# Rounded weight blocks kept from the ring, instead of whole matrices cast from DRAM to DRAM

## The diff under test

The blocks q, u, c, k, v, b, up 0 to 7 and down 0 to 7 of the first group are all loaded from the float32 weights by Pool's queue, rounded on the way, straight into their ring slots. When such a block has landed, SyncE stores the slot as it stands to a scratch in DRAM, 8 KB for each partition. Later uses load that copy. A slot is given free when its block is used and, if it was one to be kept, when its store has landed. The 10 DRAM-to-DRAM casts are gone. The folded w_out is written in the same layout (pieces of 1 KB where they were 2 KB), so its blocks too are read with 8 KB for each partition.

```diff
     def block(self, key, last_use):
+        n = len(self.blocks)
+        cast = key[0] == "ada" or key[0] in "quckvb" and key[1] == 0 or key[0] in ("up", "dn") and key[1] == 0
+        kept = cast and key[0] != "ada"
...
+        self.landed.append(sum(self.cast[m] == cast for m in range(n % 3, n + 1, 3)))
+        self.stored.append(sum(self.kept[m] for m in range(n % 3, n + 1, 3)))
...
-    win_b = dscr("win_b", [D, PROJ], BF16)
-    wout_b = dscr("wout_b", [3, D, D], BF16)
+    wscr = dscr("wscr", [22, 128, 4096], BF16)
+    wout_b = dscr("wout_b", [3, 2, 128, 4096], BF16)
-    wup_b = dscr("wup_b", [D, DFF], BF16)
-    wdn_b = dscr("wdn_b", [DFF, D], BF16)
...
+    def slot_free(e, n):
+        old = plan.blocks[n - 3][1]
...
+            written(e, old)
+        if plan.kept[n - 3]:
+            e.wait_ge(d_st[n % 3], 16 * plan.stored[n - 3])
...
-                e.dma_start(out=wout_b[s_, c * 128:(c + 1) * 128, :], in_=wob[s_][c]).then_inc(d_wob[s_], 16)
+                e.dma_start(out=wout_b[s_, :, :, c * 512:(c + 1) * 512].rearrange("h p n -> p h n"),
+                            in_=wob[s_][c].rearrange("p (h n) -> p h n", h=2)).then_inc(d_wob[s_], 16)
...
     def pool_program(e):
+        def first_block(key):
+            n = plan.block_of[key]
+            slot_free(e, n)
+            e.dma_start(out=wring[:, n % 3, :, :], in_=weight_source(key).rearrange(
                 "(c p) n -> p c n", p=128)).then_inc(d_wa[n % 3], 16)
...
                         e.tensor_tensor(aT[:, f, 0:B.W], r, r, ALU.mult).then_inc(s_aT, 1)
+                        if it == 1 and f % 4 == 3:
+                            first_block(("up", 0, f // 4 + 3) if f < 20 else ("dn", 0, 0, f // 4 - 5))
...
-            if it == 0:
-                for half in range(2):
-                    cast(wdn_b, w_down, half * 512, 512, d_cdn[half])
...
             if B is not None:
+                if it == 1:
+                    first_block(("dn", 0, 0, 3))
+                    for oc in range(3):
+                        first_block(("dn", 0, 1, oc))
                 x2_sums(B, 0)
+                if it == 1:
+                    first_block(("dn", 0, 1, 3))
                 x2_sums(B, 1)
...
-                for name in "quckvb":
-                    cast(win_b, w_in, in_col[name], 512, d_cin[name])
...
-                if it == -1:
-                    for half in range(2):
-                        cast(wup_b, w_up, half * 2048, 2048, d_cup[half])
+            if it == 0:
+                for b in range(3):
+                    first_block(("up", 0, b))
...
     def sp_program(e):
+        def block(key):
+            n = plan.block_of[key]
+            slot = wring[:, n % 3, :, :].rearrange("p c n -> p (c n)")
+            if plan.kept[n]:
+                e.wait_ge(d_wa[n % 3], 16 * plan.landed[n])
+                e.dma_start(out=copy_of(key), in_=slot).then_inc(d_st[n % 3], 16)
+                return
+            slot_free(e, n)
+            if key[0] != "o":
+                first = plan.block_of[(key[0], 0) + key[2:]]
+                e.wait_ge(d_st[first % 3], 16 * plan.stored[first])
+            e.dma_start(out=slot, in_=copy_of(key)).then_inc(d_w[n % 3], 16)
```

More of the change, by code:

```diff
@@ L23 @@
 GW = 512
-CAST_BLOCKS = 22
 PAIR_FILL = 14
@@ L96, in __init__ @@
         self.blocks, self.block_of = [], {}
+        self.cast, self.kept, self.landed, self.stored = [], [], [], []
         self.order = {}
@@ L195, in block @@
     def block(self, key, last_use):
-        self.block_of[key] = len(self.blocks)
+        n = len(self.blocks)
+        cast = key[0] == "ada" or key[0] in "quckvb" and key[1] == 0 or key[0] in ("up", "dn") and key[1] == 0
+        kept = cast and key[0] != "ada"
+        self.block_of[key] = n
         self.blocks.append((key, last_use))
+        self.cast.append(cast)
+        self.kept.append(kept)
+        self.landed.append(sum(self.cast[m] == cast for m in range(n % 3, n + 1, 3)))
+        self.stored.append(sum(self.kept[m] for m in range(n % 3, n + 1, 3)))
 def build_program(cfg):
@@ L268, in build_program @@
     plan = Plan(groups, PT)
+    kept_keys = [key for (key, last), kept in zip(plan.blocks, plan.kept) if kept]
     c0_ = 3 * ATT + NH
@@ L382, in build_program @@
     d_col, d_wfl, d_brow = sem("rows_in"), sem("wfl_in"), [sem("brow_in%d" % i) for i in range(2)]
-    d_cin = {name: sem("win_cast_" + name) for name in "quckvb"}
-    d_cup, d_cdn = [sem("wup_cast%d" % i) for i in range(2)], [sem("wdn_cast%d" % i) for i in range(2)]
+    d_st = [sem("wring_out%d" % i) for i in range(3)]
     d_wa = [sem("ada_in%d" % i) for i in range(3)]
@@ L489, in block_in, with weight_source, copy_of @@
         n = plan.block_of[key]
-        if n < CAST_BLOCKS:
-            e.wait_ge(d_wa[n % 3], 16 * (n // 3 + 1))
-        else:
-            e.wait_ge(d_w[n % 3], 16 * ((n - CAST_BLOCKS) // 3 + 1))
-        return n % 3
+        e.wait_ge((d_wa if plan.cast[n] else d_w)[n % 3], 16 * plan.landed[n])
+        return n % 3
+    def slot_free(e, n):
+        old = plan.blocks[n - 3][1]
+        if old[0] == "dnr":
+            if old[3] < 3:
+                e.wait_ge(s_dnr, 6 * old[1] + 3 * old[2] + old[3] + 1)
+            else:
+                written(e, ("dn", old[1], old[2], groups[old[1]].ntl - 1))
+        else:
+            written(e, old)
+        if plan.kept[n - 3]:
+            e.wait_ge(d_st[n % 3], 16 * plan.stored[n - 3])
+    def weight_source(key):
+        if key[0] == "up":
+            return w_up[:, key[2] * 512:(key[2] + 1) * 512]
+        if key[0] == "dn":
+            return w_down[key[3] * 1024:(key[3] + 1) * 1024, key[2] * 512:(key[2] + 1) * 512]
+        return w_in[:, in_col[key[0]]:in_col[key[0]] + 512]
+    def copy_of(key):
+        if key[0] == "o":
+            return wout_b[groups[key[1]].si, key[2]]
+        first = (key[0], 0) + key[2:]
+        return wscr[sorted(plan.block_of[k] for k in kept_keys).index(plan.block_of[first])]
     def step_out(e, a):
@@ L1143, in pool_program @@
     def pool_program(e):
-        def cast(dst, src, c0, n, sem_):
-            e.dma_start(out=dst[:, c0:c0 + n], in_=src[:, c0:c0 + n]).then_inc(sem_, 16)
         def x2_sums(B, half):
@@ L1206, in pool_program @@
         for name in "quckv":
-            first_block(name)
+            first_block((name, 0))
         e.wait_ge(s_misc, 5)
@@ L1277, in pool_program @@
             if it == -1:
-                first_block("b")
+                first_block(("b", 0))
                 for c in range(8):
                     e.dma_start(out=wo32[c], in_=w_out[c * 128:(c + 1) * 128, :]).then_inc(d_wo, 16)
-                for name in "quckvb":
-                    cast(win_b, w_in, in_col[name], 512, d_cin[name])
             final_shifted((1, 2, 3))
@@ L1308, in rows_in @@
             e.dma_start(out=vrow[r:r + n, :], in_=src).then_inc(d_vrow, 16)
-        def block(key, src):
+        def block(key):
             n = plan.block_of[key]
[L1312 to L1320, removed]
+            slot = wring[:, n % 3, :, :].rearrange("p c n -> p (c n)")
[8 more added lines that the diff above has]
+            e.dma_start(out=slot, in_=copy_of(key)).then_inc(d_w[n % 3], 16)
         def load_x(it, C, tl):
@@ L1378, in sp_program @@
                 for b in range(8):
-                    if it == 1 and b % 4 == 0:
-                        e.wait_ge(d_cup[b // 4], 16)
-                    block(("up", it - 1, b), wup_b[:, b * 512:(b + 1) * 512])
+                    block(("up", it - 1, b))
                     if b == 1 and A is not None and A.last:
@@ L1390, in dn @@
                 if B is not None:
-                    if it == 1 and oc == 0:
-                        e.wait_ge(d_cdn[half], 16)
-                    block(("dn", it - 1, half, oc), wdn_b[oc * 1024:(oc + 1) * 1024, half * 512:(half + 1) * 512])
+                    block(("dn", it - 1, half, oc))
             def x_tiles(tiles):
@@ L1416, in in_block @@
             def in_block(name):
[L1417 to L1421, removed]
+                block((name, C.idx))
             if C is not None:
@@ L1452, in out_blocks @@
                     e.wait_ge(d_wob[A.si], 16 * 8)
-                    block(("o", it, 0), wout_b[A.si, :, 0:512])
-                    block(("o", it, 1), wout_b[A.si, :, 512:1024])
+                    block(("o", it, 0))
+                    block(("o", it, 1))
             if C is None:
@@ L1471, in sp_program @@
         nt = ntl0[NG]
+        for i in range(3):
+            e.wait_ge(d_st[i], 16 * max(plan.stored[i::3]))
         e.wait_ge(d_k, 16 * nt)
```

## What the kernel has to compute

```python
def run_layer(x, c, ...):        # D_MODEL 1024, SEQ 4096, D_FF 4096, 8 heads x 64, 512 conv channels
    sh1, sc1, gt1, sh2, sc2, gt2 = jnp.split(jax.nn.silu(c) @ w_ada + b_ada, 6, axis=-1)
    h = modulate(rmsnorm(x, g1), sh1, sc1)
    q, k, v, logf, bg, u = mix_inputs(h, w_in, b_f)        # one projection, 3080 columns
    att = attend(q, k, v, logf)                            # forgetting attention, causal
    cv, conv_state = short_conv(u, conv_prev, w_conv)      # width 3
    merged = jnp.concatenate([rmsnorm(att, g_att), rmsnorm(bg * cv, g_conv)], axis=-1)
    x = x + gt1[:, None, :] * (merged @ w_out)
    h = modulate(rmsnorm(x, g2), sh2, sc2)
    x = x + gt2[:, None, :] * (jnp.square(jax.nn.relu(h @ w_up)) @ w_down)
    return x, k, v, logf, conv_state
```

## The kernel as it stood

| | |
|---|---|
| time, median of 3 runs | 4525.86 us (4524.7 to 4593.27) |
| profiled execution | 4515.84 us, span of its slowest core 4514.3 us |
| busy, share of the span | PE 88%, POOL 41%, ACT 38%, DVE 34% |
| PE waiting for `wring<-win_b`, whole span / after 700 us | 166.8 us / 47.9 us |
| PE waiting for `wring<-wout_b` / `wring<-wdn_b` | 23.6 us / 12.0 us |
| the 16 w_ada and w_adaf blocks, PE from first to last matmul | 16.0 to 123.5 us |
| iteration 0, first transposes to end of block b on PE | 258.3 to 475.7 us |
| iteration 1, first transposes to end of block b on PE | 633.0 to 709.6 us |
| DRAM-to-DRAM casts, MB each (of the result) and us to landing | w_in 6 x 1, 73.4; w_up 2 x 4, 169.5; w_down 2 x 4, 242.6 |

### Its profile

One profiled execution on the slowest core, in us unless ns is written; L12 is line 12 of the kernel. 1 busy time (PEld: TensorE's weight loads), 2 busy tenths in 40 slices (PEclk: granted clock), 3 DMA queues, 4 the chain that ended last, 5 costly groups with the idle time before them and its releaser, 6 DMA issues.

```text
span 4514.3 us, 74722 instructions; the slowest of 8 cores (4466.0 to 4514.3 us)
## 1 busy us (share of the span) xinstructions
PE 3973.9 (88%) x23205; PEld 1702.1 (38%) x23205; DVE 1547.5 (34%) x2574; ACT 1698.8 (38%) x2723; POOL 1862.6 (41%) x2674
## 2 busy tenths in 40 slices
PE   4724898999999999989689789999999999998988
PEld 1311343434343343433334344444443434343333
DVE  1311534343324242331422343534252424223232
ACT  0210324253535446365022232434354453735610
POOL 1400635353434536345143434545444452634524
PEclk8756799999999999999789799999999999999999
DMA  9999573535344351533644765544443526144143
GB/s 163 160 145 158 122 209 121 184 113 169 121 143 138 103 178 58 189 82 78 184 125 139 241 192 155 156 154 151 143 150 114 167 83 207 48 145 127 57 149 122
DMA packets 547890, 637.02 MB, mean 141 GB/s; under 512 B 33744, under 2 KB 486420, under 8 KB 547516
## 3 DMA queue, kind: packets, MB, share of 16 engines
q1 hardware_dynamic: 470544, 537.51, 39.1%
q0 software_dynamic: 45776, 54.55, 9.3%
q10 hardware_dynamic: 31200, 40.19, 2.6%
HBM read 608.66 MB, written 96.94 MB: 156 GB/s over the span
## 4 chain that ended last, share of the span: by engine, by line
PE 72%; DMA 11%; issue 5%; ACT 5%; POOL 3%; DVE 3%; another core or an unknown queue 2%; SPq 0%; POOLq 0%; DVEq 0%; ACTq 0%
PE ps L517 69%; DMA wring<-win_b 4%; DMA wring<-wout_b 2%; ACT xpr L797 1%; PE ps L599 1%; DMA wring<-w_ada 1%; ACT h0r L758 1%; DVE xpr L926 1%; POOL xpr L1171 1%; DMA wring<-w_in 1%; DMA wring<-wdn_b 1%; DMA wring<-w_adaf 1%; DMA xpr<-xp 1%; POOL xraw L1152 1%
## 5 line engine op out<-in xcount | busy, mean ns | idle before, releaser
L517 PE MATMUL ps<-hT,wring 128*128 128x512 bf16 (+1 forms) x6528 | 1503.3, 375 | 216.9 <-DMA wring<-win_b 147.6
L797 ACT ACTIVATE xpr<-ps 128x1024 bf16<-128x1024 f32 (+4 forms) x1284 | 1057.9, 873 | 815.5 <-PE ps L517 813.1
L517 PEld LDWEIGHTS ps<-hT,wring 128*128 128x128 bf16 x6528 | 567.6, 99 | 997.9 <-issue 478.1
L517 PE MATMUL ps<-wring,u 128*128 128x512 bf16 x4160 | 918.0, 382 | 13.6 <-DMA wring<-wdn_b 12.0
L1238 POOL TENSOR_TENSOR u<-tmpr 128x512 bf16<-128x512 bf16 (+1 forms) x544 | 551.0, 1017 | 428.1 <-DVE tmpr L934 424.9
L934 DVE TENSOR_SCALAR tmpr<-ps 128x512 bf16<-128x512 f32 (+1 forms) x544 | 354.7, 658 | 1086.8 <-PE ps L517 1081.6
L1160 POOL TENSOR_TENSOR Vs<-rawV,kfac 128x128 bf16<-128x128 bf16 x1284 | 518.4, 416 | 254.5 <-PE ps L517 247.7
L517 PEld LDWEIGHTS ps<-wring,u 128*128 128x128 bf16 x4160 | 405.3, 98 | 505.8 <-issue 43.7
L1152 POOL TENSOR_TENSOR xraw<-xraw,tmpr 128x512 f32<-128x512 f32 x130 | 162.8, 1281 | 842.9 <-DVE tmpr L886 842.3
L517 PE MATMUL ps<-xpr,Vs 128*64 128x512 bf16 (+4 forms) x2568 | 462.2, 361 | 28.5 <-POOL Vs L1160 11.8
L517 PE MATMUL ps<-xpr,kfacB 128*64 128x512 bf16 (+4 forms) x2568 | 444.6, 350 | 0.0
(11 more groups left out here) (122 smaller groups left out, 2706.5 us busy)
## 6 DMA issues: line engine op xcount, KB each, us to landing
wring<-wup_b SPq DMA_DIRECT2D x136, 1024.0 KB, 5.6
wring<-wdn_b SPq DMA_DIRECT2D x136, 1024.0 KB, 5.9
wring<-win_b SPq DMA_DIRECT2D x96, 1024.0 KB, 7.7
wring<-wout_b SPq DMA_DIRECT2D x34, 1024.0 KB, 12.8
xpr<-xp SPq DMA_DIRECT2D x64, 512.0 KB, 6.3
xpr<-xp SPq DMA_DIRECT2D x128, 256.0 KB, 6.6
yp<-xraw SPq DMA_DIRECT2D x64, 512.0 KB, 5.8
kp<-u ACTq DMA_DIRECT2D x64, 256.0 KB, 6.6
```

The costliest lines, as they stand in the source:

```text
L517: return e.matmul(out, lhsT=lhsT, rhs=rhs, start=start, stop=stop, skip_group_check=True)
L797: e.activation(Pr[0:TWk, a % 4, :, c0:W], psum[0:TWk, b:b + 2, c0:W], AF.Exp, scale=ATT_SCALE).then_inc(s_P, 1)
```

## Measured

The edit saved 2.6% of the run time.

The changed kernel takes 4403.97 us at its best, against 4524.7 us for the kernel before; the ratio is 0.9735, with a 95% interval of 0.9707 to 0.9764. Some executions of either kernel were disturbed and are left out of the ratio, which is why it does not follow from plain medians. A second comparison, on another occasion, gave 0.9751 (0.9734 to 0.9768). The profiled span is 4402.4 us on its slowest core, core 1. The kernel is about 110 to 120 us faster.

A forecast was written before the change was run, and what follows sets the result against it. TensorE was taken to set the end over most of the span, except from 220 to 440 us, where DMA engines were full; 120 + 8 - 30 + 12 = 110 us gained gives 4416 us, range 4380 to 4458.

The forecast's parts named there:

- the forecast's reason: From 220 to 440 us, DRAM-to-DRAM casts of w_in, w_up and w_down fill the DMA engines while TensorE stands for input-projection blocks.
- 20 of the 140 us of this stage: First transposes to end of block b, iteration 0: up to 140 us excess, 20 given back for traffic still sharing engines.
- The term of 120 us: Gain of 120 us from first transposes to the end of block b in iteration 0, as the casts go away.
- The 8 us for the x tiles: The 36.30 us wait for x tiles ahead of that stage shrinks by perhaps 8 us.
- The loss in the first group's MLP: First group's up and down blocks, now float32 from the Pool queue, land in 16.0 instead of 5.6 us: 30 us lost.
- The three parts that the forecast named: First three blocks asked for about 8 us late; down-projection ring at its limit and x tiles behind landings, 22 us more.
- the pace of the down projection: Each block costs about 7.2 us of load and 5.6 us of store against 12 us of matmuls; ring at its limit.
- 22 for this and the x tiles: 22 us lost in the down projection, its ring at the limit and x tiles waiting in SyncE's order behind landings.
- The 12 us for the layout: After 700 us, 12 of the 48 us that TensorE waits for win_b are gained from whole 8 KB lines per partition.
- The forecast's route: Later in the kernel, whole 8 KB lines per partition may shorten a block's landing; 12 us taken.
- The way to the other side: First group's down blocks arrive one by one, nothing overlapped, 346 against some 190 us: 156 us lost, 4540 us; slower 0.04.

## Looking back

### Why the prediction was right in its time, and which steps were not

The forecast was 4416 us, a gain of 110 us as the sum 120 + 8 - 30 + 12. The best measured time is 4403.97 us, with a ratio of 0.9735, and 0.9751 when it was run again. The time was met; three of the four terms were not. The first measured 27 us more than forecast, the second nothing in place of 8, the third a loss 24 us larger. The misses cancel, so that the sum came out near is in part luck.

**The main cause of the gain is the traffic of the DRAM-to-DRAM casts, which is gone from the stage of iteration 0.** That stage is the input projection of the second group, between 258 and 476 us in the kernel before. From its first transposes to the end of its last block, b, it fell from 214.2 to 67.3 us (mean of eight cores). Before, the DMA share there was 1.00 to 1.01 on every core, and TensorE waited 100.6 us for w_in's blocks on one of them. Three runs show it. The changed kernel with no casts, but with its copies written and read in rows of 1 KB in place of 8 KB for each partition, kept the stage at 68.2 us. With the casts of w_up and w_down put back it took 133.5 us, though every block of w_in still came from its own stored copy. With w_in's casts alone put back it took 79.0 us. So the forecast's reason holds, that bytes filling the engines held TensorE, and the larger part of them was w_up's and w_down's, which nothing in the stage waited for by name. The traffic left the stage and not the kernel: a core's DMA engines moved 637.02 MB before and 637.05 MB after. The first reads of w_up and w_down, and the stores that keep them, now fall in the next iteration, which TensorE fills with work: 89.69 of 110 us from 330 to 440 us, with the DMA share at 1.00.

**The forecast gave back 20 of the 140 us of this stage; none came back.** Stores, folded output weights and x tiles do still share the engines, but with the DMA share at 0.50 they delay nothing. The term of 120 us measured 147. A part of it is the clock: for the matmuls of this stage TensorE was busy 80 us at a granted clock of 0.65 before and 64 us at 0.95 after, on one core.

**The 8 us for the x tiles were no gain.** The wait for them did fall, from 36.4 to 14.4 us, but the attention before it ended 22.2 us later. With the six stores of w_in's blocks gone (and w_in cast as before), that first stretch took 219.2 us again in place of 242.7. The forecast had counted those stores in the stage of iteration 0; the trace has SyncE issue them from 137 to 200 us, inside the first projection, where Pool stood 29.18 us for one of them before it could load the next block.

**The loss in the first group's MLP was put at 30 us and is 54** (148.3 to 202.2 us). The three parts that the forecast named are there: on one core 7.5 us for the first up block, asked for too late; 34.1 us for down blocks against 3.0 before; 6.7 us for x tiles behind the landings. The step that failed is the pace of the down projection. The forecast set 7.2 us of load and 5.6 us of store for each block against 12 us of matmuls, and so saw a ring just at its limit. The transfers came near their 12.8 us: TensorE started one down block after another every 13.8 us, from the first to the seventh. But its matmuls take 7.0 us a block (55.9 us for the eight in the kernel before). By the forecast's own 12.8 us that is a shortfall of 5.8 us for each of eight blocks, 46 us, where it had put 22 for this and the x tiles. On that core the down projection took 110 us after and 61 us before.

A part of these 49 us is the clock, which the forecast left out. TensorE stops before seven of the eight blocks, and its granted clock is 0.83 from 440 to 550 us: the eight blocks take 69.0 us of matmuls where they took 55.9 before, 13 us more.

The ring of three slots, through which all blocks pass, is held up by the stores and by the float32 loads both. Without the stores of the down blocks the waits for them fell from 34.1 to 15.6 us on that core (in the mean of eight cores from 31.8 or 35.0, in the two profiles of the changed kernel, to 18.6), and this stretch from 200.0 to 179.7 us. So the stores make about half of the wait and some 20 of the 54 us; what is left goes with the pace of the float32 loads. A down block's median landing was 25.8 us with the stores, 20.3 us without them and 17.2 us with the stores in pieces of 1 KB, against 16.0 us for a w_ada block in the kernel before.

**The 12 us for the layout, copies read as 8 KB for each partition, measured 13 in the rest of the kernel** (3871.8 to 3858.5 us). That is close, though not all of it need be the layout: the kernel before with the layout alone, and all its casts, took 3862.4 us there, 9 us less than without. With the layout undone in the changed kernel the rest took 3885.6 us, 27 us longer than after; this copy had its rows of 1 KB at another pitch than the matrices before, so how the 27 us and the 13 us go together stays open. TensorE's waits for blocks of the ring after 700 us, in the mean of eight cores, were 60.8 us before, 49.4 and 46.2 us in the two profiles after, 49.9 us with the layout alone and 73.9 us with it undone. The forecast's route, a shorter landing, is there: with the layout alone a block of w_up landed in 5.1 us in place of 5.6, of w_down in 5.2 in place of 5.9, of w_in in 7.0 in place of 7.7.

**The way to the other side did not open.** It had each down load wait for a store with nothing overlapped, 156 us. TensorE waited 34.1 us for down blocks on one core. In the middle of the projection Pool asked for a block every 17 us, and a load took 25.8 us in the median, so the loads of two slots overlapped.

One thing about the cause would have been told wrongly from the two traces alone. The changes are not additive. The missing casts with copies in rows give 0.981, the layout alone with all casts gives 0.9826, and both together 0.9751. While the engines are full, a load in larger pieces comes through sooner: with only w_in's and w_out's copies in 8 KB pieces and the casts of w_up and w_down untouched, w_in's blocks landed in 14.7 to 36.0 us in place of 63.0 to 99.4 on one core, and TensorE's wait for them fell from 100.6 to 6.4 us. But the stage fell only from 214.2 to 171.3 us, since others waited longer: ScalarE stood 47.46 us in the issue of eight stores of the folded w_out, and TensorE then 33.5 us for w_out's blocks, which had to wait for these stores.

So does the float32 down block, which landed in 25.8 us beside stores in pieces of 8 KB and in 17.2 us beside the same stores in pieces of 1 KB. No run here tells this share apart from the time that an engine stands in the issue, up to 43.07 us for one load in the kernel before. The section "Specifications" of the same page of the Trainium skill puts full rate at transfers of 512 B and more. The runs differ from that by a little for one block, 5.6 us in pieces of 1 KB and 5.1 us in pieces of 8 KB, and for the whole kernel the layout undone cost 27 us.

### What to carry to other kernels

When the DMA share is at 1 for a stretch, count all bytes in it, also those that nothing waits for yet: here two matrices needed one iteration later cost more than the one whose name stood in the waits. A faster load alone then passes part of the wait on to another queue. Rounding a block on its first use and storing it from its slot saves a read (608.66 MB from HBM before, 579.30 MB after, with 96.94 MB written in both), but the store becomes part of the slot's turn, so it wants a stage with slack or one more slot, which no run tried. And when a ring is set against the matmuls it feeds, take the matmuls' time from that very stage: 7.0 us for a down block here, and not the 12 us that the forecast used.

### What the runs showed of the hardware that was not expected

- A full set of DMA engines can hold the engine that issues. Eight stores of 256 KB in pieces of 1 KB took ScalarE's queue 47.46 us to issue beside the casts and 7.35 us without them; in half as many pieces they took 5.45 us beside the casts. SyncE stood up to 43.07 us in the issue of one block in pieces of 1 KB, and under 0.59 us in pieces of 8 KB. With 22 casts in place of 10, Pool's queue was held until 364.8 us.
- Piece size shows a little in the landing of a block in the ordinary run of the kernel (5.6 us at 1 KB, 5.1 us at 8 KB), and much in a crowd: with the same casts of w_up and w_down beside them, w_in's blocks landed in 63.0 to 99.4 us at 1 KB and in 14.7 to 36.0 us at 8 KB.
- Blocks that arrive one by one cost twice: besides the waits, TensorE's granted clock was 0.83 in place of 1.00, and eight blocks of matmuls took 13 us longer.
